# Even layer of a two-layer encoder: the gate's second projection and the next tile's sums of squares move ahead of the previous tile's output projection

## What was changed

On TensorE, `au` and the sums of squares of tile i+1 are issued ahead of the output projection of tile i-1, and `au` ahead of the sums. On ScalarE, the four Gelus that evict `au` are issued right behind the squares of tile i+1, ahead of the Ln and Exp that make `rvv` (for `vn`) and `rstd` (for `xn`). No instruction is added, dropped or resized; the lists of VectorE, GpSimd and SyncE stay.

```diff
@@ pe_even
         for tb in range(4):
             self.group(pe, ("av", i, tb), "a", lambda dc: xn[:, dc, tb::4], lambda dc: self.l0_wi[:, 2, dc, :], 8)
-        if i > 0:
-            self.pe_even_out(pe, i - 1)
-        self.pe_sums(pe, ("L0", i + 1) if i + 1 < NT else ("C0", 0), range(8))
         if i == 0:
             pe.wait_ge(self.wi_in[3].s, self.wi_in[3]["all"])
         for fc in range(4):
             self.group(pe, ("au", i, fc), "a", lambda dc: self.l0_wi[:, 3, dc, fc * 128:(fc + 1) * 128], lambda dc: xn[:, dc, :], 8)
+        self.pe_sums(pe, ("L0", i + 1) if i + 1 < NT else ("C0", 0), range(8))
+        if i > 0:
+            self.pe_even_out(pe, i - 1)
         pe.wait_ge(self.hsh_in.s, self.hsh_in[i])
@@ act_even
         self.act_squares(a, nxt, range(8))
+        if i > 0:
+            a.wait_ge(V.s, V["ga", i - 1, 3])
+        else:
+            a.wait_ge(G.s, G["conv", 15])
+        for fc in range(4):
+            a.wait_ge(P.s, P["au", i, fc])
+            a.activation(self.aug[:, fc, :], self.bank_of(("au", i, fc)), AF.Gelu).then_inc(A.up(("ev", "au", i, fc)))
         a.wait_ge(V.s, V["bn", i, 3])
         if i > 0:
             a.wait_ge(V.s, V["vn", i - 1, 3])
@@ act_even
         self.act_rstd(a, nxt)
-        if i > 0:
-            a.wait_ge(V.s, V["ga", i - 1, 3])
-        else:
-            a.wait_ge(G.s, G["conv", 15])
-        for fc in range(4):
-            a.wait_ge(P.s, P["au", i, fc])
-            a.activation(self.aug[:, fc, :], self.bank_of(("au", i, fc)), AF.Gelu).then_inc(A.up(("ev", "au", i, fc)))
```

## The computation

```python
hn = rmsnorm(x, e_norm)                                   # x: (4096, 1024) per core
a_u, a_v, b_a, b_g = split(hn @ e_w_in, 4)                # four projections to 512
out_a = gelu(a_u) * (masked_gate_w @ layernorm(gelu(a_v)) + gate_b)   # gate over blocks of 128 tokens
h     = causal_depthwise_conv31(b_a * sigmoid(b_g)) + conv_b
out_b = silu(layernorm(h))
x = x + concat(out_a, out_b) @ e_w_out                    # output projection, 1024 -> 1024
x = x + cross_attention(rmsnorm(x), rmsnorm(mem))
x = x + swiglu_ffn(rmsnorm(x))
# then the odd layer (state-space mixer, cross-attention, FFN) and a final rmsnorm
```

## The kernel as it stood

| | before |
|---|---|
| time, median of 3 runs | 3885.17 us (3883.37 to 4281.37) |
| the profiled execution's own time | 3876.68 us |
| its span, slowest core (spans of all: 3831.7 to 3875.1) | 3875.1 us |
| TensorE matmul busy, share of the span | 3318.5 us, 86% |
| VectorE / ScalarE / GpSimd busy | 37% / 31% / 6% |
| TensorE's share of the chain that ended last | 67% |
| DMA's share of that chain | 11% |

### Profiler output for the unedited kernel

How to read it: one execution, slowest core, us unless ns; L and a number is a source line. 1 busy time by engine, 2 the same in 40 slices (tenths; PEclk the granted TensorE clock), 3 DMA queues, 4 the chain that set the end, 5 groups by cost and what they waited for, 6 DMA issues and landing times.

```text
span 3875.1 us, 51603 instructions; the slowest of 8 cores (3831.7 to 3875.1 us)
## 1 busy us (share of the span) xinstructions
PE 3318.5 (86%) x18184; PEld 1709.4 (44%) x18184; DVE 1438.3 (37%) x2518; ACT 1200.7 (31%) x2346; POOL 239.1 (6%) x190
## 2 busy tenths in 40 slices
PE   2429989887899999999998677675889999999998
PEld 1204545454554444444444343443555444444443
DVE  3513545454552212222213476543552222222222
ACT  1234545443441221111221343332443222232221
POOL 2030000000000000000000132230000000000000
PEclk9669999998999999999998788887999999999999
DMA  7761232358343111110115644448235101111101
GB/s 138 154 196 50 66 92 73 89 146 183 100 121 81 34 44 44 44 44 17 33 39 144 172 147 137 147 116 189 88 131 104 44 1 44 44 44 44 44 1 44
DMA packets 149143, 336.26 MB, mean 87 GB/s; under 512 B 66208, under 2 KB 82720, under 8 KB 141600
## 3 DMA queue, kind: packets, MB, share of 16 engines
q1 hardware_dynamic: 141120, 256.90, 20.8%
q0 software_dynamic: 7776, 76.06, 10.9%
HBM read 256.91 MB, written 115.87 MB: 96 GB/s over the span
## 4 chain that ended last, share of the span: by engine, by line
PE 67%; DMA 11%; DVE 8%; SPq 5%; ACT 4%; issue 3%; DVEq 0%; ACTq 0%; POOL 0%; POOLq 0%
PE ps L525 56%; PE ps L745 5%; SPq L269 4%; DMA xA<-scr_res 2%; PE ps L517 2%; DMA scr_m<-stg 2%; PE ps L672 2%; DMA scr_res<-xA 2%; ACT sq L877 1%; DMA mask<-c_mask 1%; ACT bsh L1015 1%; DMA xB<-scr_res 1%; DVE scr L1552 1%; PE ps L729 1%; DMA yb<-yev 1%
## 5 line engine op out<-in xcount | busy, mean ns | idle before, releaser
L525 PE MATMUL ps<-xn,wgu 128*128 128x512 bf16 x5632 | 1227.0, 379 | 4.0 <-ACT scr L1104 4.0
L525 PEld LDWEIGHTS ps<-xn,wgu 128*128 128x128 bf16 x5632 | 551.3, 98 | 669.5 <-issue 6.6
L1104 ACT ACTIVATE scr<-ps 128x512 f32<-128x512 f32 x352 | 210.0, 597 | 1309.2 <-PE ps L525 1308.5
L525 PE MATMUL ps<-hid,wdn 128*128 128x512 bf16 x2816 | 613.4, 380 | 0.0
L1498 DVE TENSOR_TENSOR hid<-scr,ps 128x512 bf16<-128x512 f32 x352 | 242.0, 688 | 979.0 <-PE ps L525 759.5
L525 PEld LDWEIGHTS ps<-hid,wdn 128*128 128x128 bf16 x2816 | 276.2, 98 | 333.7 <-issue 3.3
L517 PE MATMUL ps<-sq,ones_bf 128*128 128x512 bf16 x448 | 139.2, 397 | 150.6 <-ACT sq L877 135.6
L525 PE MATMUL ps<-xn,l_wi 128*128 128x512 bf16 x1024 | 244.5, 397 | 22.8 <-DVE xn L1187 12.4
L745 PE MATMUL ps<-cpt,cvw 128*128 128x256 bf16 x2048 | 255.7, 291 | 0.0
L745 PEld LDWEIGHTS ps<-cpt,cvw 128*128 128x128 bf16 x2048 | 213.5, 105 | 37.7 <-issue 0.5
L525 PE MATMUL ps<-cm,xn 128*128 128x512 bf16 x1024 | 229.3, 382 | 0.0
(11 more groups left out here) (253 smaller groups left out, 2852.9 us busy)
## 6 DMA issues: line engine op xcount, KB each, us to landing
xA<-scr_res SPq DMA_DIRECT2D x76, 512.0 KB, 6.6
xB<-scr_res SPq DMA_DIRECT2D x76, 512.0 KB, 6.6
scr_res<-xA SPq DMA_DIRECT2D x60, 512.0 KB, 4.4
scr_res<-xB SPq DMA_DIRECT2D x56, 512.0 KB, 4.3
scr_res<-xC SPq DMA_DIRECT2D x44, 512.0 KB, 3.9
wgu<-ffn_gu POOLq DMA_DIRECT2D x22, 1024.0 KB, 42.5
xC<-scr_res SPq DMA_DIRECT2D x40, 512.0 KB, 7.2
wdn<-ffn_dn POOLq DMA_DIRECT2D x8, 1408.0 KB, 31.5
```

The source lines that it names most:

```text
L525: i = pe.matmul(pb, lhs(k), rhs(k), start=k == 0, stop=k == n - 1)
L1104: a.activation(self.scr[:, hc % 2, :], self.bank_of(("ga", li, u, hc)), AF.Silu).then_inc(A.up(("ev", "ga", li, u, hc)))
```

## Measured

The kernel now needs 1.5% less time.

The kernel with the change takes 0.9845 of the time of the kernel before, 95% interval [0.9806, 0.9884]: some 60 us less (45 to 75) on 3885.2 us, about 3825. The median of its six runs is 3831.5 us (3805.5 to 4046.2). The profiled execution took 3805.5 us.

The account below looks back on a forecast made before the run. TensorE was taken to bound the even layer, with a hole before the output projection; 7 x (6.9 us wait + 1.4 us slow clock) = 58 us off 3885 gives 3826 us, range 3806 to 3848.

Parts of the forecast that it names:

- The price of the wait: Even layer, TensorE before the output projection: 6.85 us idle for `bs` plus some 1.4 us of slow clock a tile.
- The clock term: Output projection behind the wait for `bs`: granted clock 0.75 slows its first matmuls, costing some 1.4 us a tile.
- The work moved covers the wait: `au` (6.90 us) and the sums (3.02 us) fill the hole; projection reached some 3 us behind the landing of `bs`.
- What comes behind holds: Behind the last residual, the convolution (8.20 us) and gate cover the some 8.4 us until TensorE needs `xn`.
- the chain to the next `bs` is not pushed out: Behind the convolution, `ga` ends as late as before, so the next `bs` comes no later.
- The other side: `rstd` behind four Gelus holds back `xn`, `ga`: TensorE waits 8.4 us, `bs` slips 6 more; 3927 us; over 2% slower 0.02.
- The sum: Seven tiles of the even layer: 7 x (6.9 + 1.4) = 58 us off 3885, giving 3826 us.

## Looking back

### Why the prediction was right, and what it missed

**The main cause, shown.** TensorE's wait for the turned tile `bs`, in front of the output projection, was filled with work that was ready. With that wait alone taken out of the kernel before (the projection reads `ga` in place of `bs`), the seven tiles of the even layer became 61.7 us shorter, 8.8 us a tile. With TensorE's half of the change alone they became 60.5 us shorter. The whole change made them 48.3 us shorter, in a measured difference of some 60 us (45 to 75).

**The price of the wait: right, a little low.** The prediction took 6.9 us of wait and 1.4 us for the slow clock behind it, 8.3 us a tile; measured with the wait taken away, it is 8.8. On the core read closely the excess lies in the first three tiles, where the work behind the wait took 1.7 to 2.4 us less, and not 1.4. The clock term is real: with the change the granted clock over the projection's first 6 us went from 0.75 to 1.00, and the first four matmuls from 1.66 to 0.87 us. By the Trainium skill, "TensorE: Matmul & The Clock Gate", section "What's actually happening", the array runs at 1.2 or 2.4 GHz. The trace agrees: 512 columns take 0.42 us behind the wait and 0.216 us elsewhere.

**The work moved covers the wait: right.** The prediction had the projection reached some 3 us behind the landing of `bs`. In the trace it starts 4.6 us behind the issue of the last DMA to `bs`, where it started 1.5 us behind it when it had to wait: a margin of about 3 us. The amount matters: with the sums of squares alone in the hole (3.0 us of work) a tile gained 3.1 us, and the slow clock stayed in five of seven tiles on the core read.

**What comes behind holds: right for VectorE, wrong for ScalarE.** `xn` was ready in time (429.67 to 435.05; TensorE begins to read it at 436.71), and `ga` ends 14.4 us behind the convolution's start, as before (six of seven tiles before and five of seven after, on one core). But the conclusion drawn from that, "the chain to the next `bs` is not pushed out", failed, by one table load.

In the order of before, the last functions that needed a table in a tile were the Gelus of `au`, and the next tile's Tanh, which evicts the GLU's gate, followed with no load. Now the Ln and Exp of `rstd` come last, and the Tanh is preceded by a load of 1.28 us. Counted from the convolution's start, the Tanh moved from 14.6 to 15.9 us and the DMAs to `bs` from 27.8 to 29.1. The output projection has 3 us in hand and did not feel it; `av` did. The number of loads in a tile is the same, five; one moved from a place where nothing waited to the chain from `ga` over the LayerNorm and 16 SiLUs to the next Tanhs, the GLU's product `hb`, and the PSUM bank that `av` needs. TensorE waits there 1.4 us in most tiles and 3.6 in tile 1: 12.4 us in all. With ScalarE's old order kept and only TensorE's changed, the Tanh had no load ahead of it, that wait was 1.3 us in all, and a tile 56.5 us in place of 57.7. That half of the diff cost the change 12 us (48.3 against 60.5): some 1.3 us in each later tile and 2.8 to 5.5 in the first. ScalarE had been idle for 4.39 us ahead of the load, which stands behind its wait for `ga`; whether the load could be drawn into that idle time no run tested.

By the Trainium skill, "ScalarE: Activation LUTs", section "What ACT_TABLE_LOAD costs", a switch is a load of about 1283 ns and a drain of about 1380 ns. The trace agrees with the first; of the second it shows nothing, for the Tanh starts 0.01 us behind the load, and a tile is 1.3 us longer by it.

**The other side.** The prediction's strongest rival was that `rstd`, behind the Gelus, holds back `xn` and `ga`, at 14.4 us a tile. With TensorE's order changed too it did not happen in six of the seven tiles, since the sums then end 14 us ahead of the convolution. In the first tile no output projection stands between the sums and the convolution, and there it did: `xn` starts 5.3 us behind the convolution's start, where 2.7 is usual after the change, `ga` ends at 16.6 us, and the wait for `hb` that follows is the one of 3.6 us. `rvv`, which stands ahead of `rstd`, was the one waited for (VectorE waited 11.59 us for it before `vn`). With ScalarE's order changed alone it happened in every tile: `xn` starts 4.7 us behind the convolution's start in place of 0.3, and the seven tiles take 23.5 us more, of which 1.6 us a tile through `ga` and 1.3 through the table load.

**The sum: right, in part by luck.** 58 us was forecast, to 3826 us (3885 less 58 is 3827, a slip of 1 us), in a range of 3806 to 3848; measured were some 60, to about 3825. In the layer itself the change gave 48.3 us: of the 61.7 us of price TensorE's new order collects 60.5, and 12 are given back, most of it to the table load. The measured difference of some 60 us (45 to 75) holds 12 us more, in stages that vary by as much between cores and executions. These are not explained here, and it is by them that the total came out beside the forecast.

### What to carry to other kernels

A regular wait of the bounding engine is worth its length and the slow clock behind it, and ready work moved into it gains what it covers: here 8.8 us a tile for a visible wait of 6.9, nearly all of it won back by 9.9 us of ready work. But work that comes in small pieces, paced by another engine, can fill the time and leave the clock down: here 3.0 us of such work gained 3.1 us and no more. When an activation moves on ScalarE, write down which function now follows which across the turn of the loop: the same number of table loads, here five a tile, can be free or on the critical chain. Where a change has two halves on two engines, time each alone: here one half gave more than the whole.

### What the runs showed of the hardware that was not expected

The granted clock and the idle time before it. In the kernel after the change, behind 48 waits of 1.40 to 1.78 us (six on each core), `av` ran at its usual pace every time: 16 matmuls in 3.62 us. Behind waits of 3.00 to 3.63 us it went either way. With ScalarE's order changed alone, cores 4 to 7 had 28 waits of 3.00 to 3.27 us; 5 were followed by 3.62 us and 23 by 5.30 or more, and the granted clock over the 4 us behind two such waits of core 5 was 1.00 and 0.60. In tile 1 of the kernel after, a wait of 3.6 us was followed by 3.62 us on three cores and by 5.30 to 6.26 on five. So waits of one and the same length did not settle it. With the sums of squares alone moved into the hole there was no wait over 1.4 us in the tile shown, but the matmuls were strung out by ScalarE's squares, with TensorE 49% and 76% busy in two stretches of 3 us, and the clock fell as well, from 0.97 to 0.50, the lower of its two levels.

The early end of `au` in the last tile lets GpSimd start two large loads (`cm`, `cvw`) while the 16 small DMAs to `hsh` are still being issued. On core 1 of the kernel after the change:

```profile
705.78 18.03 SPq L263 DMA_DIRECT2D hsh<-hb  x16
...
706.62 0.59 POOL L430 DMA_DIRECT2D cm<-scr_m  x1 [30.39 <-PE ps L517]
...
726.38 4.92 POOL L434 COPY hsh<-hsh 128x384 bf16<-128x384 bf16 x1 [18.64 <-DMA hsh<-hb]
...
731.55 10.26 PE L672 MATMUL ps<-hsh,conv 128*128 128x128 bf16 x144 [8.54 <-POOL hsh L434]
```

The 16 issues take 18.03 us, where 10.2 to 11.9 us is usual in the tile before; then GpSimd's copy within `hsh`, which the convolution needs, takes 4.92 us where it takes 0.51 to 0.66 on the other cores; and the convolution waits 8.54 us for `hsh`. On all eight cores the issues of that tile took 14.2 us or more, and in the kernel before, where the two loads start behind them, 10.0 to 11.4. On the other seven cores the convolution waited 0.6 to 2.8 us, about as in the kernel before (2.4), so most of core 1's loss is the long copy. With TensorE's order changed alone one core of eight showed the same: a copy of 4.76 us and a wait of 8.54. Why the copy is long there is not shown. Core 1's last period is 66.4 us, the others' 58.5 to 60.7 (67.6 to 68.0 before): there the last tile's gain is nearly lost.
